# Order of four groups of loads, the pace of one scaling step and the sum of one x tile, in an eight-core decoder block

## The diff under test

Five edits. The u1 parts go out every second step beside u0, and z0 now goes out after the steps with z1. The scaling of query tile 0 (`to_mTa`) goes from two heads a step for four steps to one head a step for eight, with the store of it a little later. The sum of squares of x tile 2 is taken by TensorE from the f32 row `sxacc`, not from the split row. `mTa` and `mTg` of tile 2 are loaded after groups 8 and 12 of the last down projection. The output weights of the second pair and the stores of tile 0 are issued in another order.

```diff
-    for k in range(16):
-        early_parts.setdefault(8 + k, []).append(("u%d" % (k // 8), k % 8))
     for k in range(8):
-        early_parts.setdefault(24 + k, []).append(("z0", k))
+        early_parts.setdefault(8 + k, []).append(("u0", k))
+        early_parts.setdefault(16 + 2 * k, []).append(("u1", k))
...
-                    if (q, h, n) in ((1, 2, 0), (3, 1, 1)):
+                    if (q, h, n) in ((1, 2, 3), (3, 1, 1)):
                         store_mTa(q - 1)
...
-            e.wait_ge(s_g, g_f1(0, NFG - 1, 15) + 1)
+            e.wait_ge(s_g, g_f2(0, NFG - 1, 7, 0) + 1)
             load_mTa(2)
+            e.wait_ge(s_g, g_f2(0, NFG - 1, 11, 0) + 1)
             load_mTg(2)
             o2 = p_out(2, 0)
             load_out(o2)
             store_out(0, 0)
             load_out(o2 + 1)
             store_out(0, 1)
+            load_out(o2 + 2)
             store_out(0, 2)
-            load_out(o2 + 2)
+            load_out(o2 + 3)
             store_out(0, 3)
-            load_out(o2 + 3)
             for n, i in enumerate((3, 2, 1, 0)):
+                load_out(o2 + 4 + n)
                 e.wait_ge(s_out[0][i], 16)
                 load_x(3, i)
-                load_out(o2 + 4 + n)
                 if n == 1:
                     load_mTg(3)
...
             def x_sum(oi):
                 if oi <= 1:
                     e.wait_ge(s_xa0, 8 * (oi + 1))
+                elif oi == 2:
+                    e.wait_ge(s_xa, 8)
                 else:
-                    e.wait_ge(s_xhl, oi - 1)
+                    e.wait_ge(s_xhl, oi - 2)
...
-                        if oi <= 1:
+                        if oi <= 2:
                             ins = e.matmul(ps[PS_F][:, b:b + 1], lhsT=sxacc[:, b * 128:(b + 1) * 128], rhs=ones_f[:, 0:1], start=True, stop=True)
                             continue
...
-                if oi <= 1:
+                if oi <= 2:
                     e.matmul(ps[PS_ST][:], lhsT=ones_f[:], rhs=sxacc[:], start=True, stop=True).then_inc(s_xsum, 1)
...
-                        if n_mean + 1 <= n < n_mean + 5:
-                            to_mTa(2 * st, 2 * (n - n_mean - 1), Ls[st])
-                            to_mTa(2 * st, 2 * (n - n_mean - 1) + 1, Ls[st])
+                        if st == 1 and n_mean + 1 <= n < n_mean + 5:
+                            to_mTa(2, 2 * (n - n_mean - 1), Lm)
+                            to_mTa(2, 2 * (n - n_mean - 1) + 1, Lm)
+                        if st == 0 and n_mean + 2 <= n:
+                            to_mTa(0, n - n_mean - 2, Lc)
+                    if st == 0 and u == TAIL_U + 1 and n < 3:
+                        to_mTa(0, n + 5, Lc)
...
+                if oi == 2:
+                    return
                 e.wait_ge(s_xa, 8 * (oi - 1))
                 e.tensor_copy(out=xhl[:, 0, :], in_=sxacc[:]).then_inc(s_xhi, 1)
-                e.wait_ge(s_xhi, oi - 1)
+                e.wait_ge(s_xhi, oi - 2)
...
-            for i in range(8):
-                load_w_part("z1", i)
+            for name in ("z0", "z1"):
+                for i in range(8):
+                    load_w_part(name, i)
```

## What the kernel has to compute

```python
D_MODEL = 2048; BATCH = 4; SEQ = 4096; N_ATTN_HEADS = 8; HEAD_DIM = 128; CHUNK = 128; D_FF = 8192
h = rmsnorm(x, norm_mix_g[l])
z = jnp.einsum('bsd,de->bse', h, w_in[l])        # q | k | v | gate logits | zu | zv
log_f = jax.nn.log_sigmoid(z[..., o3:o4] + b_f[l])
attn = forgetting_attention(q, k, v, log_f)      # softmax(q.k/sqrt(D) + F[t] - F[s]), F = cumsum(log_f), causal
gm = chunked_spatial_gating(zu, zv, ln_g, ln_b, w_s, b_s)   # gelu(zu) * (tril(w_s) @ layernorm(gelu(zv)) + b_s)
merged = jnp.concatenate([rmsnorm(attn, attn_out_g[l]), rmsnorm(gm, gmlp_out_g[l])], axis=-1)
x = x + jnp.einsum('bse,ed->bsd', merged, w_out[l])
h2 = rmsnorm(x, norm_ffn_g[l])
a = jax.nn.relu(jnp.einsum('bsd,df->bsf', h2, w_ff1[l]))
x = x + jnp.einsum('bsf,fd->bsd', a * a, w_ff2[l])
return rmsnorm(x, norm_final_g)
```

## Baseline

| quantity | value |
|---|---|
| median of three runs | 3147.14 us |
| profiled execution | 3149.12 us, span of its slowest core (core 4) 3147.6 us |
| TensorE (PE) busy | 3086.5 us, 98% of the span |
| GpSimd (POOL) busy | 1042.0 us, 33% |
| load of an MLP weight piece of 1 MB, median to landing | 9.0 us |
| the first such load after the last up-projection group of tiles 0 and 1 (issued at 2067.11 us) | 16.94 us |
| `mTa` and `mTg` of tile 2 issued by SyncE | 2066.70 and 2067.12 us |
| SyncE: second store of tile 0, third store, then the third piece of output weights | 2125.95, 2135.70, 2136.12 us |
| that piece, to landing | 10.02 us |
| partition sum of x tile 2: last add on GpSimd ends; first and last product on TensorE | 137.0 us; 139.66 to 140.45 us |
| `Q`, attention and projection products, 600 to 700 us | TensorE busy 92.95 us |

### Its profile

One profiled execution on the slowest core, in us unless ns is written; L12 is line 12 of the kernel. 1 busy time (PEld: TensorE's weight loads), 2 busy tenths in 40 slices (PEclk: granted clock), 3 DMA queues, 4 the chain that ended last, 5 costly groups with the idle time before them and its releaser, 6 DMA issues.

```text
span 3147.6 us, 47005 instructions; the slowest of 8 cores (3132.3 to 3147.6 us)
## 1 busy us (share of the span) xinstructions
PE 3086.5 (98%) x15265; PEld 1477.7 (47%) x15265; DVE 1405.9 (45%) x2308; ACT 894.7 (28%) x1431; POOL 1042.0 (33%) x1074
## 2 busy tenths in 40 slices
PE   7999999999999999999999999999999999999998
PEld 4555555444444444444444444444444444444445
DVE  4314234753446365666666565435232233233225
ACT  3231304652232234344444434121201100100113
POOL 1352411780003356656556665143200000000005
PEclk9999999999999999999999999999999999999999
DMA  9667448872135656656556555546744443443443
GB/s 208 180 142 168 114 94 115 144 122 59 41 119 190 131 100 104 106 94 108 107 105 106 98 94 86 130 106 207 171 89 75 81 77 71 81 80 69 79 81 121
DMA packets 97387, 350.26 MB, mean 111 GB/s; under 512 B 9984, under 2 KB 36736, under 8 KB 67200
## 3 DMA queue, kind: packets, MB, share of 16 engines
q0 software_dynamic: 25728, 163.62, 30.7%
q1 hardware_dynamic: 51456, 163.71, 21.1%
q10 hardware_dynamic: 19968, 19.92, 1.8%
HBM read 466.73 MB, written 52.49 MB: 165 GB/s over the span
## 4 chain that ended last, share of the span: by engine, by line
PE 92%; DMA 3%; POOL 1%; DVE 1%; issue 1%; ACT 1%; SPq 0%; POOLq 0%; ACTq 0%; DVEq 0%
PE ps L1185 28%; PE ps L1204 27%; PE ps L895 12%; PE ps L848 5%; PE ps L904 4%; PE ps L1086 3%; PE ps L1088 3%; PE ps L974 3%; PE ps L962 3%; PE ps L868 1%; DMA KV<-Vs 1%; DMA xq<-x_ext 1%; DMA wringb<-w_ff 1%; POOL acc L2027 0%; PE ps L983 0%
## 5 line engine op out<-in xcount | busy, mean ns | idle before, releaser
L1204 PE MATMUL ps<-aT,wringb 128*128 128x512 bf16 (+1 forms) x4224 | 927.4, 373 | 4.4 <-DMA wringb<-w_ff 3.9
L1185 PE MATMUL ps<-h2T,wring 128*128 128x512 bf16 x4096 | 924.0, 379 | 1.2 <-DVE X L1822 1.2
L1204 PEld LDWEIGHTS ps<-aT,wringb 128*128 128x128 bf16 x4224 | 412.3, 98 | 470.6 <-issue 11.4
L1185 PEld LDWEIGHTS ps<-h2T,wring 128*128 128x128 bf16 x4096 | 400.2, 98 | 477.0 <-issue 2.8
L2027 POOL TENSOR_TENSOR accm<-accm,Pm 128x512 f32<-128x512 f32 (+3 forms) x416 | 435.3, 1046 | 217.6 <-ACT Pm L1378 195.0
L1873 DVE TENSOR_TENSOR X<-X,ps 128x512 f32<-128x512 f32 (+1 forms) x528 | 346.5, 668 | 315.4 <-PE ps L1204 315.2
L895 PE MATMUL ps<-hT,W 128*128 128x512 bf16 x2048 | 482.8, 381 | 0.1
L1378 ACT ACTIVATE Pm<-Tm,NEGF 128x512 bf16<-128x512 f32 x448 | 302.6, 676 | 483.3 <-DVE Tm L1631 259.5
L1631 DVE SCALAR_TENSOR_TENSOR Tm<-ps,Fm 128x512 f32<-128x512 f32 x448 | 283.0, 632 | 293.8 <-PE ps L962 250.0
L1498 ACT ACTIVATE aT<-ps 128x512 bf16<-128x512 f32 x256 | 152.4, 595 | 859.8 <-DVE ps L1867 859.2
L1867 DVE SCALAR_TENSOR_TENSOR ps<-ps,R 128x512 f32<-128x512 f32 x256 | 178.7, 698 | 444.9 <-PE ps L1185 443.4
(11 more groups left out here) (193 smaller groups left out, 2199.5 us busy)
## 6 DMA issues: line engine op xcount, KB each, us to landing
wring<-w_ff POOLq DMA_DIRECT2D x64, 1024.0 KB, 9.1
wringb<-w_ff POOLq DMA_DIRECT2D x64, 1024.0 KB, 9.0
wring<-w_out_b SPq DMA_DIRECT2D x26, 1024.0 KB, 6.5
xq<-x_ext SPq DMA_DIRECT2D x16, 1024.0 KB, 13.1
xq<-x_own SPq DMA_DIRECT2D x16, 1024.0 KB, 8.5
X<-x_own SPq DMA_DIRECT2D x16, 1024.0 KB, 12.3
KVm<-KTs SPq DMA_DIRECT2D x56, 256.0 KB, 6.5
KVm<-Vs SPq DMA_DIRECT2D x56, 256.0 KB, 8.5
```

What stands on the lines that cost most here:

```text
L1185: ins = e.matmul(ps[PS_FF[m_f1(p, fg, n) % 3]][:], lhsT=wring[slot_of[piece]][:, c, j * 128:(j + 1) * 128], rhs=h2T[hf][:, c, :], start=(i ...
L1204: ins = e.matmul(ps[PS_FF[m % 3]][:, a:z], lhsT=wring2[slot_of[piece]][:, c, j * 128:(j + 1) * 128], rhs=aT[:, hf, c, a:z], start=(c == 0) ...
```

## Measured

New time over old: 0.996, so close to no change.

The kernel took 3134.19 us (median of 6 runs) against 3147.25 us for the kernel before, run beside it. The ratio is 0.996, with a 95% interval of 0.9948 to 0.9973: faster by 0.27 to 0.52%. The forecast of 3136 us, range 3129 to 3144, held. The profiled execution took 3131.26 us; its slowest core spans 3129.7 us.

A forecast was written before the change was run, and what follows sets the result against it. TensorE, busy for 98% of the span, was taken to bound the kernel; gap gains of 3 + 2 + 1.7 + 3.9 + 2 less 1.5 for z1 made 11.1 us, giving 3136 us, range 3129 to 3144 us.

The forecast's parts named there:

- Bound by TensorE, only gaps can be won: Whole kernel: TensorE is busy for 98% of the span, so only its idle gaps can be won; each edit aims at one.
- The operands of tile 2 loaded later: Last down projection: moving the operand loads away from a weight that took 16.94 us to land removes a 3.9 us wait.
- Third piece of output weights no longer behind the third store: Output weights: the piece no longer stands behind the third store, which takes 2 of a 2.5 us wait.
- The sum of x tile 2 as one f32 row: Split row of x tile 2: skipping both casts removes a 2.2 us gap, products cost about half a microsecond more: 1.7 us.
- One head a step: Attention scores: VectorE's score work no longer queues behind two scalings, taking 2 of 3.8 us of waits for biased scores.
- Keys and values: Key and value loads: fewer bytes share the DMA engines and GpSimd issues eight loads fewer between adds; 3 of 4.4 us.
- z1, now issued last of 16 parts: z projection: sixteen parts would end near 739 us, z1 is needed at 736.2 us; costs up to 3 us, counted 1.5.

## Looking back

### Why the forecast of 3136 us held, and which of its steps did not

The main cause of the gain is that gaps of TensorE were taken away, with the half clock that followed them: in the mean of the cores TensorE is idle for 9.8 us less in the five changed stages, the full clock gave 4.8 us more on the same products, and the dearer f32 sum took 1.0 us back. The kernel took 3134.19 us against 3147.25 us, ratio 0.996 (0.9948 to 0.9973). In the mean of the cores the four changed stages that gained are shorter by 14.5 us and one is longer by 0.8 us; the 888 us of MLP behind them are the same to 0.02 us. Half of the gain, 7.3 us, lies in the last down projection of the first pair of tiles and the output projection behind it, where only when and in which order SyncE issues its loads and stores was changed.

**Bound by TensorE, only gaps can be won: right.** It is busy for 98% of the span before and after. By stage the forecast was 1.7 us for the f32 sum, 5 for attention, 3.9 and 2 for the down and the output projection, less 1.5 for z; measured were 1.7, 5.6, 3.5, 3.8 and less 0.8 in the mean of the cores. That the sum held is in part luck, since a term for the clock was missing and others were too large or too small.

**The operands of tile 2 loaded later, behind groups 8 and 12 of the last down projection, to spare a weight that landed late, 3.9 us: right in mechanism, 3.4 us in the mean.** With this edit alone the kernel's ratio to the one before was 0.9985 (0.9973 to 0.9997). The weight that TensorE waited for lands after 8.0 to 10.6 us instead of 13.0 to 16.9, and the stage falls to 56.1 us on all cores from a mean of 59.6 in the four profiles without the edit. Before, the wait followed the landing core by core: 0.3 and 0.4 us where it took 13.0 and 13.4 us, 3.5 to 3.9 us where it took 16.5 to 16.9. The 3.9 us was read from the slowest core. That core gained 6.9 us, 3.0 more than its wait, because its clock had gone to 0.50 around the end of the wait; the core that waited 0.3 us gained 0.6. The loads of SyncE and those of GpSimd slow each other. The Trainium skill, "DMA: Bandwidth & Descriptors", section "Issuing engines are not separate DMA queues", says that loads started by different engines end up on the same 16 DMA engines and interleave; this case's trace agrees, with 16.7 us for that weight beside the two operand loads and 8.0 without them, on core 1.

**Third piece of output weights no longer behind the third store, 2 of 2.5 us: too small.** With this order alone the kernel's ratio was 0.9988 (0.9977 to 0.9999) and the output projection takes 111.35 us against a mean of 114.7 in the four profiles without it, 3.3 us. The forecast took the listed wait and left out the wait for VectorE of 0.8 to 1.0 us on four cores in the same stage and the clock, which fell on two cores.

**The sum of x tile 2 as one f32 row, a gap of 2.2 us less half a microsecond of dearer products, 1.7 us: the right number by luck, with one term too small and one left out.** The gap of 2.2 us for the two casts is gone. But the f32 products cost 1.8 us (136.57 to 138.40 us on core 1 after) where the bf16 ones took 0.85 (139.47 to 140.32 us on core 0 before): a full microsecond more, not half of one. Of the 1.2 us that this leaves, 0.8 show on cores whose clock did not fall: 58.1 to 57.3 us. The other 0.9 us of the mean of 1.7 are the clock: in the five profiles with the split row the stage takes 58.0 to 58.2 us on 21 of 40 cores and 59.6 to 59.9 us on the other 19; with the f32 row it takes 57.1 to 57.4 us on all eight. The stretch behind the gap in the kernel before, where the clock is the third number from the right (1.00 and 0.64), on core 0 and then on core 4:

```profile
140.00:144.00 4.00, 3.95 (x21) 1.95 (x20) 2.75 (x8) 1.64 (x4) 0.00 (x0) 1.00 1.40 348
...
140.00:144.00 4.00, 4.00 (x13) 1.55 (x12) 2.76 (x7) 1.74 (x4) 0.00 (x0) 0.64 1.21 356
```

**One head a step takes 2 of the 3.8 us of waits for VectorE: the step that failed.** The waits were not removed, they were spread. With this edit alone (ratio 0.9992, 0.998 to 1.0004), on a core that waits for no keys, TensorE waits 6.3 us in the stage in 14 small gaps, against 5.8 us with one gap of 2.8. What was won is the clock: with two heads a step it fell to 0.50 near the gap (from 0.8 us before its end to 6.4 us behind it) on all 32 cores of four profiles; with one head a step it did at this place on none of 16. The gain from that is 2.0 us of busy time for the same products (202.4 to 200.4 us in the mean), the forecast's number from another mechanism. The Trainium skill, "TensorE: Matmul & The Clock Gate", section "What's actually happening", says that the clock has two states, 1.2 and 2.4 GHz, and that idleness brings the lower one; the rows agree: whole stretches stand at 0.50 or at 1.00, and values between them only where the clock changed within a stretch. A forecast that adds up waits can't see this term. In sum over the changed stages the clock stood for up to 5.6 us a core before and 0.0 after, and the forecast of 11.1 us fell short of the measured 13 us.

**Keys and values, 3 of 4.4 us: too large.** The wait of 4.4 us stood on two of eight cores; the others had 0.4 to 3.5. The new order of the u and z loads alone (ratio 0.9996, 0.9984 to 1.0007) shortens the attention stage by 2.4 us in the mean, of which 1.7 are waits for keys and values, and by 1.5 us where the heads are already scaled one at a time (208.7 to 207.2). These waits, too, can cost clock, which the forecast left out: of the eight that were 2.0 us or longer in the six profiles, six had the half clock behind them.

**z1, now issued last of 16 parts, costs 1.5 us, up to 3: within its bounds.** The wait is 2.8 and 2.3 us on cores 0 and 7, 0.5 or less on the others, 0.8 us of the stage in the mean. The mean hides what it does: these two are the slowest cores of that profile, 3129.7 and 3129.5 us, while the other six end at 3123.8 to 3127.6 us. Core 0, the chain that ended last, from 720 us; the z part was issued at 698.39 us.

```profile
698.39 30.69 DMA W<-w_in
729.07 0.25 issue
729.32 15.70 PE ps L906 x72
```

Whether the u and z order is worth having in the whole change stays open. In the mean it gives 1.5 us in the attention stage and takes 0.8 us in the z stage, but the slowest core counts; the change without it was not run.

### What to carry to other kernels

When the busiest engine is TensorE, read the granted clock behind each of its gaps before pricing them: two gaps of the same sum can cost differently, and splitting one gap of 2.8 us into many of 1.0 us or less paid 2.0 us though the waiting did not shrink. Look at what each in-order queue waits for ahead of the load that is needed next: a load that stood behind a store's wait for 10 us cost 3.3 us, and moving two loads that nobody needed for 60 us away from one that was needed in 13 gave 3.4. Price a wait as a mean over the cores, and then ask which core will be the slowest after the change.

### What the runs showed of the hardware that was not expected

- The length of a gap alone does not tell whether the clock falls. Behind the gap of 2.1 to 2.2 us at the sum of x tile 2 it fell on 19 of 40 cores; behind the gap of 2.4 to 2.8 us in the attention stage on 32 of 32; behind waits of 2.3 to 3.2 us for z on none of four; behind waits of 2.0 to 3.0 us for keys and values on six of eight. The attention stage is the one where small waits for VectorE and ScalarE follow the gap: on core 4 before, TensorE was busy for 2.40 of the 4 us from 600 us on, at full clock, and the clock fell only at 605 us. That these waits decide it is not shown.
- Partition sums in f32 are dear: four products of one column and one of 512 columns took 1.8 us, against 0.85 us for eight and two in bf16 (to the start of the next product).
- Two 1 MB loads of SyncE, issued together with two weight loads of 1 MB of GpSimd, held these up: on core 1 they landed after 16.7 and 20.8 us, and after 8.0 and 13.2 us with the two loads moved away.
